# Linear attention scores as keys times queries, with no transpose of the masked scores

## The diff under test

The scores' matmuls swap their operands: keys are the weights and queries move, so the result stands with keys on the partitions, as the output matmuls need it. The transpose, its identity matrix and its semaphore go; the mask is built for the turned tile. VectorE multiplies scores and mask twice, into an fp32 tile and into the fp16 high half, and subtracts the second from the first for the low half. TensorE's next scores wait for both products.

```diff
 def scores(hd, G, c, off, n):
...
                     if (v := ROW(hd, max(c - 1, 0))):
                         pe.wait_ge(s_am, v)
+                        pe.wait_ge(s_ath, v)
                     for I in range(n // bl):
                         keys = kv[I][:, G % 2, (c - 1) % 4, :] if I else buf(k1, 1, G, w)[:, off:off + bl]
-                        nc.tensor.matmul(p_at[I * bl:(I + 1) * bl, 0:(I + 1) * bl],
-                                         buf(q1, 0, G, w)[:, off + I * bl:off + (I + 1) * bl], keys, start=True,
+                        nc.tensor.matmul(p_at[0:(I + 1) * bl, I * bl:(I + 1) * bl], keys,
+                                         buf(q1, 0, G, w)[:, off + I * bl:off + (I + 1) * bl], start=True,
                                          stop=True).then_inc(s_at, 1)
-
-                def transpose_att(hd, c):
-                    pe.wait_ge(s_am, ROW(hd, c))
-                    if (v := past(ROW(hd, c) - 1)) is not None:
-                        pe.wait_ge(s_og, v)
-                        pe.wait_ge(s_sq, v)
-                    nc.tensor.transpose(p_att, att32[:, :], ident[:, :]).then_inc(s_att, 1)
...
                         nc.vector.tensor_tensor(att32[:, :], p_at[:, 0:P], mask[:, :], ALU.mult).then_inc(s_am, 1)
-                        dve.wait_ge(s_att, ROW(hd, c))
-                        nc.vector.tensor_copy(att[0][:, :], p_att).then_inc(s_ath, 1)
+                        nc.vector.tensor_tensor(att[0][:, :], p_at[:, 0:P], mask[:, :], ALU.mult).then_inc(s_ath, 1)
+                        dve.wait_ge(s_am, ROW(hd, c))
                         dve.wait_ge(s_ath, ROW(hd, c))
-                        nc.vector.tensor_tensor(att[1][:, :], p_att, att[0][:, :], ALU.subtract).then_inc(s_atl, 1)
+                        nc.vector.tensor_tensor(att[1][:, :], att32[:, :], att[0][:, :], ALU.subtract).then_inc(s_atl, 1)
```

More of the change, by code:

```diff
@@ L1715, in gla_mix @@
         mask = m.sb("mask", [P, P], F16)
-        ident = m.sb("ident", [P, P])
         cst = m.sb("consts", [P, 3])
@@ L1725, in gla_mix @@
         p_at, p_o, p_s = m.ps("att", [P, 512]), m.ps("o", [P, 512]), m.ps("state_part", [P, 512])
-        p_att = p_o[:, DV:DV + P]
         s_wp = [m.sem(f"last_w_loaded{q}") for q in range(4)]
@@ L1749, in gla_mix @@
         s_vl, s_az = m.sem("v_lo_done"), m.sem("att_psum_zero")
-        s_att, s_ath, s_atl = m.sem("att_turned"), m.sem("att_hi_done"), m.sem("att_lo_done")
+        s_ath, s_atl = m.sem("att_hi_done"), m.sem("att_lo_done")
         s_o, s_ds, s_S = m.sem("o_psum"), m.sem("dS_psum"), m.sem("state_done")
@@ L1755, in gla_mix @@
         s_bl, s_bp, s_bs, s_bo = m.sem("bias_loaded"), m.sem("bias_psum"), m.sem("bias_rows"), m.sem("bias_copied")
-        NCONST = 5
+        NCONST = 4
         AS = 16.0
@@ L1961, in _ @@
             def _(pool):
-                nc.gpsimd.memset(ident[:, :], 0.0).then_inc(s_c, 1)
                 nc.gpsimd.memset(mask[:, :], 1.0).then_inc(s_c, 1)
@@ L1968, in _ @@
                 pool.wait_ge(s_c, NCONST)
-                nc.gpsimd.affine_select(out=ident[:, :], in_=ident[:, :], compare_op=ALU.not_equal, fill=1.0, base=0,
-                                        pattern=[[-1, P]], channel_multiplier=1).then_inc(s_c, 1)
                 nc.gpsimd.affine_select(out=mask[:, :], in_=mask[:, :], compare_op=ALU.is_ge, fill=0.0, base=0,
-                                        pattern=[[-1, P]], channel_multiplier=1).then_inc(s_c, 1)
+                                        pattern=[[1, P]], channel_multiplier=-1).then_inc(s_c, 1)
                 def group(hd, G):
@@ L2040, in _ @@
                 split(0, range(PIECES))
-                act.wait_ge(s_c, NCONST + 2)
+                act.wait_ge(s_c, NCONST + 1)
                 act.wait_ge(s_a1p, 1)
@@ L2177, in project, with project_vr @@
                         mm.then_inc(done, 1)
-                def project_vr(hd, G, c, off, n, ks, between):
+                def project_vr(hd, G, c, off, n, ks):
                     tk, _ = tokens(G, off, n)
@@ L2191, in project_vr @@
                         for a, b in ((0, 0), (1, 0), (0, 1)):
-                            for work in between if b else []:
-                                work()
                             for k in ks:
@@ L2200, in project_vr @@
                     for k in ks:
-                        for work in between if k == ks[-(3 * len(ks) // 8)] else []:
-                            work()
                         mm = three_pass(nc, p_vr[cc % 2][0:n, cols], H_hi[:, k, tk], H_lo[:, k, tk], wvr[0][:, k, cols],
@@ L2254, in _ @@
                         scores(*R)
-                    turn = [lambda: transpose_att(R[0], R[2])] if R and R[2] else []
                     work_on, ks = (V, range(KT // 2, KT)) if V and i in HALVED else (V, range(KT)) if V else (begun(i), range(KT // 2))
                     if work_on:
[L2258 to L2261, removed]
+                        project_vr(*work_on, ks)
                     if R:
@@ L2285, in _ @@
                 split(0, range(PIECES))
-                dve.wait_ge(s_c, NCONST + 2)
+                dve.wait_ge(s_c, NCONST + 1)
                 def gate(hd, G):
```

## The program it belongs to

```python
def _gla_chunk_step(S, inp):
    qc, kc, vc, gc = inp
    bc = jnp.cumsum(gc, axis=1)
    o_inter = jnp.einsum('bthd,bhde->bthe', qc * jnp.exp(bc), S)
    causal = jnp.tril(jnp.ones((GLA_CHUNK, GLA_CHUNK), dtype=bool))
    diff = bc[:, :, None] - bc[:, None, :]
    decay = jnp.exp(jnp.where(causal[None, :, :, None, None], diff, -jnp.inf))
    att = jnp.einsum('bthd,bshd,btshd->bhts', qc, kc, decay)
    o_intra = jnp.einsum('bhts,bshe->bthe', att, vc)
    ...
    return S_new, o_inter + o_intra
```

## Where the time went without the edit

| what | value |
|---|---|
| median of 3 runs | 2242.24 us |
| profiled execution's own time | 2240.97 us |
| its span | 2239.3 us |
| TensorE busy (PE) | 2168.3 us, 97% |
| VectorE busy (DVE) | 1384.6 us, 62% |
| ScalarE busy (ACT) | 1137.8 us, 51% |
| GpSimd busy (POOL) | 1046.5 us, 47% |

### One profiled run, no edit

One profiled execution on the slowest core, in us unless ns is written; L12 is line 12 of the kernel. 1 busy time (PEld: TensorE's weight loads), 2 busy tenths in 40 slices (PEclk: granted clock), 3 DMA queues, 4 the chain that ended last, 5 costly groups with the idle time before them and its releaser, 6 DMA issues. The chain is left out here.

```text
span 2239.3 us, 34220 instructions
## 1 busy us (share of the span) xinstructions
PE 2168.3 (97%) x12858; PEld 1089.7 (49%) x12858; DVE 1384.6 (62%) x2174; ACT 1137.8 (51%) x2165; POOL 1046.5 (47%) x790
## 2 busy tenths in 40 slices
PE   8999999999899899999999999899899999999998
PEld 4555555554344444444445444344465554444443
DVE  6999999987654534544534544577558885445232
ACT  7766665577774333543434434433358885334111
POOL 2988888878888222112122121276248887000000
PEclk9999999999999999999999999999999999999999
DMA  6011011024335142210301112355536664103222
GB/s 220 29 48 44 29 45 44 29 101 135 105 119 182 43 61 67 63 41 19 84 20 30 21 35 66 113 159 144 157 71 118 124 101 81 62 1 104 95 94 94
DMA packets 237723, 178.99 MB, mean 80 GB/s; under 512 B 188847, under 2 KB 208943, under 8 KB 236536
## 3 DMA queue, kind: packets, MB, share of 16 engines
q1 hardware_dynamic: 237560, 176.81, 29.3%
HBM read 96.65 MB, written 35.80 MB: 59 GB/s over the span
## 5 line engine op out<-in xcount | busy, mean ns | idle before, releaser
L1179 DVE SCALAR_TENSOR_TENSOR cv_tap_sum<-cv_glu,cv_prm,cv_tap_sum 128x1024 f32<-128x1024 f32 x326 | 418.9, 1288 | 11.9 <-ACT cv_tap_sum L667 2.4
L932 POOL TENSOR_TENSOR mixed<-mixed,cv_tap_products 128x1024 f32<-128x1024 f32 x153 | 364.0, 2379 | 77.6 <-ACT cv_tap_products L682 62.2
L101 PE MATMUL cv_proj<-H_hi,cv_w_ga 128*128 128x416 f16 (+1 forms) x640 | 216.8, 339 | 8.0 <-DVE H_lo L1152 8.0
L102 PE MATMUL cv_proj<-H_lo,cv_w_ga 128*128 128x416 f16 (+1 forms) x640 | 216.8, 339 | 0.0
L103 PE MATMUL cv_proj<-H_hi,cv_w_ga 128*128 128x416 f16 (+1 forms) x640 | 216.7, 339 | 0.0
L101 PE MATMUL gm_vr<-gm_wvr_hi,H_hi 128*128 128x512 f16 x512 | 195.3, 381 | 0.0
L102 PE MATMUL gm_vr<-gm_wvr_lo,H_hi 128*128 128x512 f16 x512 | 194.5, 380 | 0.0
L103 PE MATMUL gm_vr<-gm_wvr_hi,H_lo 128*128 128x512 f16 x512 | 194.2, 379 | 0.0
L1987 POOL TENSOR_TENSOR gm_q_inter<-gm_q_rel,gm_block_decays 128x512 f32<-128x512 f32 x16 | 16.8, 1048 | 373.2 <-ACT gm_block_decays L2077 373.2
L682 ACT ACTIVATE cv_tap_products<-cv_glu,cv_prm 128x1024 f32<-128x1024 f32 x138 | 151.6, 1138 | 35.9 <-POOL mixed L932 35.8
L2091 ACT ACTIVATE gm_v_r<-gm_vr 128x256 f16<-128x256 f32 x68 | 26.1, 384 | 276.5 <-PE gm_vr L103 272.6
(11 more groups left out here) (470 smaller groups left out, 5539.2 us busy)
## 6 DMA issues: line engine op xcount, KB each, us to landing
cv_w_stage<-conv_w SPq DMA_DIRECT2D x24, 512.0 KB, 4.0
mixed<-gla_w SPq DMA_DIRECT2D x8, 1024.0 KB, 5.3
go_rows<-h_rows SPq DMA_DIRECT2D x16, 512.0 KB, 4.2
h_rows<-go_rows SPq DMA_DIRECT2D x16, 512.0 KB, 3.2
pl_sums_a<-h_rows SPq DMA_DIRECT2D x16, 512.0 KB, 3.5
out<-pl_sums_a SPq DMA_DIRECT2D x16, 512.0 KB, 2.6
cv_tap_products<-gate_z SPq DMA_DIRECT2D x24, 256.0 KB, 4.6
mixed<-xT SPq DMA_DIRECT2D x12, 416.0 KB, 8.5
```

The lines of the kernel that those rows point to most:

```text
L101: nc.tensor.matmul(out, w_hi, x_hi, start=first, stop=False)
L102: nc.tensor.matmul(out, w_hi, x_lo, start=False, stop=False)
L932: nc.gpsimd.tensor_tensor(c_unit(U), c_unit(U), prod[:, r % 3, :], ALU.add).then_inc(s_add, 1)
L1179: nc.vector.scalar_tensor_tensor(out=acc_unit(U), in0=window(U, k), scalar=col(U // 2, k), in1=acc_unit(U), op0=ALU.mult, op1=ALU.add).the ...
```

## Timing with the edit

The kernel now needs 0.55% more time.

The changed kernel takes 2254.63 us (median of 4 runs, 2254.16 to 2256.44) against 2242.10 us of the kernel before (4 runs): a ratio of 1.0055, with a 95% interval of 1.0042 to 1.0068, or 12.5 us more. The profiled execution of the changed kernel is its slowest run, 2256.44 us (that of the kernel before took 2240.97), so what follows compares stretches within the linear attention and not the spans.

A forecast was written before the change was run, and what follows sets the result against it. The prediction took TensorE's time in each of the 64 linear attention chunks, plus its few waits for VectorE, as the bound. Transposes 7 plus waits 6 minus dearer scores 6 gave 7 us less, 2235 us, range 2228 to 2254.

The forecast's parts named there:

- TensorE bounds this stage: Linear attention mixer, 811 to 1409 us: TensorE hardly ever idle, VectorE busy under half; TensorE's time per chunk counts.
- Seven us for the transposes: TensorE, each chunk: removing the pipelined transpose saves 0.11 us between starts, about 7 us over 64, not 18.1 us.
- Six us for waits: TensorE's waits before transposes (6.1 us, mask) and output matmuls (3.1 us, low half): 6 of 9.2 us counted as saved.
- Six us for dearer scores: Score matmuls with 32 to 128 key columns as weights: 0.1 us a chunk added for changing widths, 6 us.
- The other side: Score matmuls: each width drains the array before the next load, 1.2 us replacing 0.45, 2277 us; slower given 0.19.

## Review

### Why the prediction was wrong

The forecast was 2235 us, 7 us faster; the kernel became 12.5 us slower, 0.6 us past the upper end of the range, 2254 us. The main cause: with keys as weights, the score matmuls of a chunk cost TensorE 0.92 us in place of 0.45 us. 0.47 us times 64 chunks is 30 us, more than everything that the change saves. With the old operands put back and all else as changed, the kernel took 2229.3 us, 25 us less.

- **That TensorE bounds this stage was right.** A regular slot, the work of one chunk, takes the changed kernel 7.18 us and took the kernel before 6.84; the longer scores lengthened the slot nearly one for one, less the transpose (0.47 - 0.11 = 0.36 us, against 0.34).
- **Seven us for the transposes was right.** With the old operands put back and no transpose a slot takes 6.73 us against 6.84: 0.11 us, times 64 is 7 us. The 18.1 us of busy time of that group would have been the wrong number.
- **Six us for waits was too low.** TensorE's waits for VectorE fell by only 3.2 us, from 9.2 to 6.0. But over the 63 intervals between the chunks' scores, 0.345 us each (7.18 less 6.84) would be 21.7 us more, and 11.5 were measured, so 10 us came back. 7.1 us of them lie at the three changes of head: the two intervals at the first one fell from 13.19 to 11.51 us where two slots made 0.69 more due. There TensorE had waited 1.53 us for the mask and 0.47 for the low half, and then its matmuls ran at half speed (0.42 us where they take 0.27), a loss that the forecast had put at nothing. Another 2.4 us lie in the last six chunks, where only half a projection runs beside a chunk: it had been too short to hide the transpose and the two operations behind it, and the output matmuls waited for the low half, which they no longer do.
- **Six us for dearer scores was the step that failed: it measured 30.** It stood on 0.025 us for a short matmul with full weights, read from fp16 matmuls, and on 0.1 us more a chunk for the widths. These weights are fp32. The measured price is 0.85 ns a column and load, two loads a block: 0.54 us a chunk, and only 32 moving columns to hide them behind. Three gaps of 0.09 to 0.12 us, at the entry and at each change of width up to 96 columns, make 0.33 us. In the kernel before, the weights were 32 columns each in columns of their own: their loads ran side by side, the long keys moved, and gaps at entry and exit made about 0.18 us. With keys still as weights but cut into 32-column tiles in columns of their own, the scores take 0.46 us and the kernel 2230.7 us: the shape of the weights is the cause, not the swap.
- **The other side was named, but as the less likely one.** Four widths that each drain the array were put at 1.2 us and 2277 us. The gaps exist, but they are about a third of the 0.92 us, and half of them had been paid before; the loads, which that sentence did not price by columns, are the rest. Widening the blocks to 96, 96, 96 and 128 columns, which removes the gaps and adds loads, gave 2245.0 us; 128 throughout gave 2252.8 us.

The sum with measured terms is 30 - 7 - 10 = 13 us slower, against 12.5 measured. The 10 is what the same intervals left over, so the sum alone proves little; its parts are told apart below.

The Trainium skill names both mechanisms, with a price for the loads alone. In "TensorE: Matmul & The Clock Gate", under "LDWEIGHTS (loading the stationary operand)", it gives a load as columns / 1.2 ns, which makes 107 ns for 128 columns, an estimate; this trace agrees with 0.11 us between the two fp32 loads of 128 columns. The Trainium skill says on the same page, under "Weight-path perf modes — Fast Weight Load (FWL) and DoubleRow", that the fast load is for full 128-column weights that are not fp32, which agrees with the fp16 matmuls 0.025 us apart from which the forecast took its price. The Trainium skill's "TensorEngine Tiling (Array Packing)", under "Key Properties", says that a change of tiling mode drains the engine and that different tiles load and multiply in parallel; the gaps of 0.1 us and the twenty narrow passes in 0.46 us agree. Its "Available Configurations" list no 96-column mode, and there is no gap between 96 and 128 columns here.

The clock, by rows: the kernel before around the first, second and third change of head (window, its length, busy us of PE, PEld, DVE, ACT and POOL, then the granted clock, DMA share, GB/s),

```profile
925.00:945.00 20.00, 18.00 (x122) 8.61 (x120) 10.35 (x30) 7.12 (x21) 7.92 (x16) 0.91 0.15 31
1080.00:1105.00 25.00, 23.00 (x145) 11.00 (x143) 15.04 (x39) 12.66 (x31) 7.91 (x16) 0.93 0.12 25
1250.00:1275.00 25.00, 23.00 (x154) 11.68 (x146) 11.04 (x34) 9.11 (x28) 8.10 (x16) 0.93 0.18 32
```

and of the changed kernel:

```profile
925.00:945.00 20.00, 18.68 (x118) 9.79 (x117) 13.19 (x34) 10.03 (x23) 1.74 (x2) 1.00 0.08 16
1080.00:1105.00 25.00, 23.68 (x144) 12.36 (x145) 16.99 (x48) 14.30 (x39) 2.09 (x4) 1.00 0.06 13
1250.00:1275.00 25.00, 23.68 (x147) 12.48 (x146) 16.25 (x42) 14.27 (x36) 6.21 (x12) 1.00 0.12 25
```

and, at the first change, of the kernel with the old operands put back and no transpose:

```profile
925.00:945.00 20.00, 18.01 (x132) 9.37 (x130) 10.74 (x34) 7.02 (x22) 8.15 (x16) 1.00 0.28 73
```

The waits at the first of these, and the matmuls behind them, in the timeline of the kernel before:

```profile
931.02 0.33 PE L2229 MATMUL gm_o<-gm_ident,gm_att_masked 128*128 128x128 f32 x1 [1.53 <-DVE gm_att_masked L2352]
...
932.15 0.88 PE L2243 MATMUL gm_o<-gm_state,gm_q_inter 128*128 128x256 f32 x2 [0.47 <-DVE gm_attT_lo L2356]
932.83 0.42 PE L101 MATMUL gm_o<-gm_v_r,gm_attT_hi 128*128 128x256 f16 x1
```

What the granted clock lacks of 1, times the window, is 1.8 us in each, 5.3 us in all: an estimate of what the lower of its two levels (1.2 GHz, not 2.4) cost the kernel before. TensorE also stood idle 0.68 us less at each change (2.00 us became 1.32), 2.0 us in all; together that is 7.3 us, against the 7.1 us that came back there.

The kernel with the old operands bears the clock's part out: it stood idle as long, 1.99 us of the 20, its granted clock stayed at 1.00, and its two intervals at the first change took 11.06 us, not 13.19. Less two transposes of 0.11 us, that is 1.9 us. Each kernel's trace is one execution, so how often the clock falls at these places is not known.

### What to carry to other kernels

When operands are swapped in small fp32 matmuls, price the weights by columns and loads, and ask what moves long enough to hide them; a price read from fp16 matmuls doesn't serve. Keep the weights of one group at one narrow tile width; one wide width is not enough, as 128 columns throughout gave 2252.8 us. Cutting them into 32-column tiles that lie in different columns made the twenty passes of the swapped operands as quick as the eight of the old ones, 2230.7 us, 12 us below the kernel before, with the transpose still gone. A removed operation is worth its distance between starts, not its busy time.

### What the runs showed of the hardware that was not expected

- A load of fp32 weights costs 0.85 ns a column for each of two passes, and with 32 moving columns it sets the pace: 192 columns more a chunk, 32 of them hidden behind the matmul ahead, took 0.14 us.
- Changing to or from tiles of 32 or 64 columns leaves a gap of 0.09 to 0.12 us; blocks of 96 columns behave as 128-column ones do and leave none.
- Loads for different 32-column groups run side by side: twenty passes of 32 columns in 0.46 us, where eight passes of 32 to 128 columns took 0.92 us.
- The length of a wait did not decide whether the clock fell. The kernel before fell to the lower level at all three changes of head, behind waits of 1.53 and 0.47 us. With the old operands one wait of 1.99 us at the first change left the granted clock at 1.00. With blocks of 96 columns the same wait, 1.56 or 1.57 us, came at all three, and the clock fell at the second alone (0.93). What decides it is left open.
